# Seven products instead of eight for 13 of 22 gate/up pairs, and where their weight sums are kept

**Profiler page.** One profiled execution on the slowest core, in us unless ns is written; L12 is line 12 of the kernel. 1 busy time (PEld: TensorE's weight loads), 2 busy tenths in 40 slices (PEclk: granted clock), 3 DMA queues, 4 the chain that ended last, 5 costly groups with the idle time before them and its releaser, 6 DMA issues.

```text
span 2687.3 us, 37446 instructions
## 1 busy us (share of the span) xinstructions
PE 2642.6 (98%) x15123; PEld 2235.7 (83%) x15123; DVE 1821.6 (68%) x2738; ACT 1285.0 (48%) x1956; POOL 26.7 (1%) x45
## 2 busy tenths in 40 slices
PE   9989999999999999999999999999999999999998
PEld 8777888988777888987889888888777888888996
DVE  7885746656885746666657556899978844674664
ACT  6784423336784423344323334445688453442332
POOL 0000000000000000000000000000000000000000
PEclk9999999999999999999999999999999999999999
DMA  6303233334203223232232242222222422223322
GB/s 217 94 2 110 95 90 107 94 90 163 79 2 110 102 86 110 95 106 82 83 114 95 90 158 79 72 78 71 78 92 90 133 95 94 94 92 91 116 84 74
DMA packets 80429, 255.80 MB, mean 95 GB/s; under 512 B 9600, under 2 KB 12800, under 8 KB 79872
## 3 DMA queue, kind: packets, MB, share of 16 engines
q1 hardware_dynamic: 77744, 240.29, 27.7%
q0 software_dynamic: 2512, 13.11, 1.4%
HBM read 241.30 MB, written 8.39 MB: 93 GB/s over the span
## 4 chain that ended last, share of the span: by engine, by line
PE 89%; DVE 6%; ACT 4%; issue 1%; DMA 0%; DVEq 0%; SPq 0%; ACTq 0%
PE PS L1607 22%; PE PS L1608 22%; PE PS L1609 22%; PE PS L1636 4%; PE PS L1638 4%; PE PS L1637 4%; PE PS L1886 1%; DVE WLO L2419 1%; PE PS L1868 1%; ACT WHI L1974 1%; PE PS L1566 1%; PE PS L1655 1%; PE PS L1654 1%; PE PS L1656 1%; PE PS L1832 0%
## 5 line engine op out<-in xcount | busy, mean ns | idle before, releaser
L2419 DVE TENSOR_TENSOR WLO<-WR,WHI 128x1024 fp32r<-128x1024 f32 (+4 forms) x482 | 518.6, 1080 | 402.8 <-ACT WHI L1974 400.4
L1974 ACT CAST WHI<-WR 128x1024 fp32r<-128x1024 f32 (+4 forms) x482 | 448.4, 931 | 525.4 <-PE PS L1609 410.9
L1607 PE MATMUL PS<-HHI,WHI 128*128 128x512 f32 x1680 | 670.4, 399 | 0.9 <-ACT Z L2086 0.9
L1609 PE MATMUL PS<-HHI,WLO 128*128 128x512 f32 x1680 | 654.9, 390 | 0.0
L1608 PE MATMUL PS<-HLO,WHI 128*128 128x512 f32 x1680 | 654.9, 390 | 0.0
L1607 PEld LDWEIGHTS PS<-HHI,WHI 128*128 128x128 f32 x1680 | 315.9, 188 | 70.6 <-issue 5.0
L1609 PEld LDWEIGHTS PS<-HHI,WLO 128*128 128x128 f32 x1680 | 315.5, 188 | 66.9
L1608 PEld LDWEIGHTS PS<-HLO,WHI 128*128 128x128 f32 x1680 | 316.0, 188 | 66.1 <-issue 4.4
L1607 PE MATMUL PS<-FHI,WHI 128*128 128x512 f32 x693 | 269.6, 389 | 0.0
L1608 PE MATMUL PS<-FLO,WHI 128*128 128x512 f32 x693 | 269.6, 389 | 0.0
L1609 PE MATMUL PS<-FHI,WLO 128*128 128x512 f32 x693 | 269.6, 389 | 0.0
(11 more groups left out here) (434 smaller groups left out, 4426.3 us busy)
## 6 DMA issues: line engine op xcount, KB each, us to landing
WR<-in_stream SPq DMA_DIRECT2D x338, 512.0 KB, 3.3
WR<-in_stream SPq DMA_DIRECT2D x64, 384.0 KB, 3.0
WR<-in_stream SPq DMA_DIRECT2D x64, 320.0 KB, 2.9
xkeep<-X POOLq DMA_DIRECT2D x3, 2048.0 KB, 9.1
X<-xkeep POOLq DMA_DIRECT2D x24, 256.0 KB, 5.6
WR<-in_stream SPq DMA_DIRECT2D x16, 328.0 KB, 4.3
ROT<-RQ SPq DMA_DIRECT2D x40, 64.0 KB, 2.0
X<-in_xin SPq DMA_DIRECT2D x8, 256.0 KB, 5.7
```

Of the source, the lines that this page charges most:

```text
L1607: e.matmul(out, hi[:, i, :], xhi, start=first, stop=False)
L1609: t = e.matmul(out, lo[:, i, :], xhi, start=False, stop=final)
L1974: e.copy(hi, raw).then_inc(S["act_high"], 1)
L2419: e.tensor_tensor(lo, raw, hi.bitcast(F32), ALU.subtract).then_inc(S["dve_low"], 1)
```

**Timings so far.**

- time before, median (range of 3): 2689.13 us (2689.08 to 2689.93)
- the profiled execution: its time, its span: 2689.1 us, 2687.3 us
- TensorE matrix products, busy (share of the span): 2642.6 us (98%)
- VectorE, ScalarE, busy: 1821.6 us (68%), 1285.0 us (48%)
- mean granted TensorE clock (1 is full speed): 0.996

**Task.**

```python
def swiglu_ffn(x, w_in, w_out):               # stages 3 and 4, the second block
    g, u = jnp.split(x @ w_in, 2, axis=-1)
    return (jax.nn.silu(g) * u) @ w_out
...
h = rms_norm(x, norm_ffn_w[i])                # stages 1 and 2, the first block, i = 0 and 1
g = jnp.einsum("bld,df->blf", h, w_gate[i])
u = jnp.einsum("bld,df->blf", h, w_up[i])
x = x + jnp.einsum("blf,fd->bld", jax.nn.silu(g) * u, w_down[i])
```

**Change tried.** Pairs by seven are now 5, 6, 8, 9, 10, 11, 12, 14, 15, 17, 18, 20, 21; in the third stage 7 stands in place of 5, 6 and 8. That is 13 + 13 + 11 + 13 = 50 pairs in place of 4 x 9 = 36. Three of the four weight sums (`TS`, `THI`, `TLO`) have two sets each, used in turn. The fourth (`tsumb`, `thib`, `tlob`), used by the product `u` = 5, is made in the half slot of the low part (`WS` lies over `WLO`) and its high part in the half slot of `WHI`, which the seven products otherwise leave free; it waits for the slot to be released. The first product's copy (`P1`) has two buffers in turn, and the third product's copy goes to the other half of its PSUM bank. The table of durations by which the program's order is made is changed to match, and a raw slot is released by `tsumb`.

```diff
 DOWN = (((0, 6), (6, 5)), ((11, 6), (17, 5)))
-SEVEN = range(5, FT, 2)
+SEVEN = {f: ((5, 6, 8) if f != 2 else (7,)) + (9, 10, 11, 12, 14, 15, 17, 18, 20, 21) for f in range(4)}
 PRODUCTS = ((0, 0, True), (1, 0, True), (2, 0, True), (0, 1, False), (0, 0, False), (1, 0, False), (2, 0, False))
...
+def two_before(f, j):
+    i = SEVEN[f].index(j)
+    return SEVEN[f][i - 2] if i >= 2 else None
+
+
 class Order:
...
         m = NORM_FFN[f]
-        for pair in SEVEN:
+        for pair in SEVEN[f]:
             at_ = self.slots.index((gate, i, 0, DT, pair * P, P))
             self.pair_of[at_] = self.pair_of[at_ + 1] = (f, pair)
+            self.halved.add(at_ + 1)
         self.x["sv", f] = list(self.x_now)
...
             for j in part:
-                if j == SEVEN[0] - 1:
-                    self.spawn(self.weight_sums(f, j + 1))
-                if j in SEVEN and j + 2 in SEVEN:
+                if j + 2 in SEVEN[f]:
                     self.spawn(self.weight_sums(f, j + 2))
-                if j in SEVEN:
+                if j in SEVEN[f]:
                     self.seven(f, gate, up, i, up0, j)
...
         self.slot_of["seven", f, j] = slots
-        self.run(lambda: ("tlo", f, j, 1) in self.n)
         for u in range(7):
+            if u == 1:
+                self.run(lambda: ("tlo", f, j) in self.n)
+            elif u == 5:
+                self.run(lambda: ("tlob", f, j) in self.n)
             for r in range(4):
...
             yield 0.1
+        used = two_before(f, j)
+        if used is not None:
+            yield from self.added(("srow", f, used, 3, 3))
+            yield from self.until(("srow", f, used, 3, 3))
         yield self.add("tsum", f, j)
+        yield self.add("thi", f, j)
+        self.add("tlo", f, j)
+        while self.used + SPL <= last:
+            yield 0.1
+        yield self.add("tsumb", f, j)
         self.advance()
-        if j - 2 in SEVEN:
-            yield from self.until(("srow", f, j - 2, 5, 3))
-        for k in range(2):
-            self.add("thi", f, j, k)
-        for k in range(2):
-            yield ("thi", f, j, k)
-            self.add("tlo", f, j, k)
+        yield self.add("thib", f, j)
+        self.add("tlob", f, j)
...
     SLO = sb("SLO", 176, [4, 4, 256], F32R)
-    THI = sb("THI", 192, [4, T], F32R)
-    TLO = sb("TLO", 206, [4, T], F32R)
-    WT = sb("WT", 200, [2, T]), sb("WT2", 214, [2, T])
+    THI = sb("THI", 192, [2, 3, T], F32R)
+    TLO = sb("TLO", 206, [2, 3, T], F32R)
+    TS = sb("TS", 206, [2, 3, T])
+    WS = sb("WS", 48, [SPL, SLOT])
     SV = sb("SV", 192, [4, 256])
     SUMS = sb("SUM1", 196, [4, 256]), sb("SUM2", 206, [4, 256]), sb("SUM4", 210, [4, 256]), sb("SUM3", 200, [4, 256])
-    P1, Q5 = sb("P1", 72.75, [256]), sb("Q5", 218, [256])
+    P1 = sb("P1", 72.75, [256]), sb("P1B", 218, [256])
...
+    def first(f, j):
+
+        return P1[SEVEN[f].index(j) % 2][:, :]
+
+    def sums(f, j):
+
+        b = SEVEN[f].index(j) % 2
+        return (x[:, b, :, :].rearrange("p u c -> p (u c)") for x in (TS, THI, TLO))
+
     def block_weights(f, j, u):
...
             return hi[:, 4:8, :], lo[:, 4:8, :]
-        i = {1: 1, 2: 0, 3: 3, 5: 2}[u]
-        return (x[:, i, :].rearrange("p (r c) -> p r c", r=4) for x in (THI, TLO))
+        if u == 5:
+            hi, lo = weights(k_up)
+            return hi[:, 0:4, :], lo[:, 0:4, :]
+        i = {1: 1, 2: 0, 3: 2}[u]
+        return (x[:, SEVEN[f].index(j) % 2, i, :].rearrange("p (r c) -> p r c", r=4) for x in (THI, TLO))
...
                     elif u == 1:
-                        q.wait_ge(S["dve_xlow"], n["tlo", f, j, 1])
+                        q.wait_ge(S["dve_xlow"], n["tlo", f, j])
                         q.wait_ge(S["dve_xlow"], n["sslo", f, 3])
...
                     elif u == 5:
+                        q.wait_ge(S["dve_xlow"], n["tlob", f, j])
                         q.wait_ge(S["dve_gs"], n["pd", f, j])
...
                     q.wait_ge(S["pe_slot"], k - SPL + 1)
-                if k in o.pair_of and k - 1 in o.pair_of:
+                if k in o.halved:
                     hi, raw = hi[:, T:2 * T], raw[:, T:2 * T]
...
             elif kind == "thi":
-                f, j, k = a
+                f, j = a
+                total, hi, _ = sums(f, j)
                 q.wait_ge(S["dve_scale"], n["tsum", f, j])
-                if j - 2 in SEVEN:
-                    q.wait_ge(S["pe_prod"], o.product_end[f, j - 2, 5])
-                e.copy(THI[:, 2 * k:2 * k + 2, :].rearrange("p u c -> p (u c)"), WT[k][:, :, :].rearrange("p u c -> p (u c)")
-                       ).then_inc(S["act_xhigh"], 1)
+                e.copy(hi, total).then_inc(S["act_xhigh"], 1)
+            elif kind == "thib":
+                f, j = a
+                k = o.slot_of["seven", f, j][1]
+                q.wait_ge(S["dve_scale"], n["tsumb", f, j])
+                e.copy(WHI[:, k % SPL, 0:T], WS[:, k % SPL, 0:T]).then_inc(S["act_xhigh"], 1)
             elif kind == "snap":
...
                 q.wait_ge(S["pe_prod"], o.product_end[f, j, 2 * k])
-                if j - 2 in SEVEN:
-                    q.wait_ge(S["dve_gs"], n["cc", f, j - 2])
-                e.copy((P1, Q5)[k][:, :], PS[o.bank["seven", f, j, 2 * k]][:, HALVES[0]]).then_inc(S["act_uhi"], 1)
+                if k == 0 and two_before(f, j) is not None:
+                    q.wait_ge(S["dve_gs"], n["ww", f, two_before(f, j)])
+                bank = PS[o.bank["seven", f, j, 2 * k]]
+                e.copy(bank[:, HALVES[1]] if k else first(f, j), bank[:, HALVES[0]]).then_inc(S["act_uhi"], 1)
             elif kind == "uhi":
...
                     q.wait_ge(s_w[k % RAW], 16 * (k // RAW + 1))
-                q.wait_ge(S["dve_xlow"], n["tlo", f, j - 2, 1] if j - 2 in SEVEN else n["sslo", f, 3])
-                settle(e.tensor_tensor(WT[0][:, 0, :], gate[:, 0:T], up[:, 0:T], ALU.add))
-                e.tensor_tensor(WT[1][:, 0, :], up[:, 0:T], up[:, T:2 * T], ALU.add)
-                settle(e.tensor_tensor(WT[0][:, 1, :], WT[0][:, 0, :], up[:, T:2 * T], ALU.add))
-                e.tensor_tensor(WT[1][:, 1, :], WT[0][:, 1, :], gate[:, T:2 * T], ALU.add).then_inc(S["dve_scale"], 1)
+                used = two_before(f, j)
+                if used is None:
+                    q.wait_ge(S["dve_xlow"], n["sslo", f, 3])
+                else:
+                    q.wait_ge(S["pe_prod"], o.product_end[f, used, 3])
+                t1, t2, t4 = (TS[:, SEVEN[f].index(j) % 2, i, :] for i in range(3))
+                settle(e.tensor_tensor(t1, gate[:, 0:T], up[:, 0:T], ALU.add))
+                settle(e.tensor_tensor(t2, t1, up[:, T:2 * T], ALU.add))
+                e.tensor_tensor(t4, t2, gate[:, T:2 * T], ALU.add).then_inc(S["dve_scale"], 1)
+            elif kind == "tsumb":
+                f, j = a
+                k = o.slot_of["seven", f, j][1]
+                up, _, _ = slot_tiles(k)
+                q.wait_ge(S["pe_slot"], k - SPL + 1)
+                e.tensor_tensor(WS[:, k % SPL, 0:T], up[:, 0:T], up[:, T:2 * T], ALU.add).then_inc(S["dve_scale"], 1)
             elif kind == "tlo":
-                f, j, k = a
-                q.wait_ge(S["act_xhigh"], n["thi", f, j, k])
-                e.tensor_tensor(TLO[:, 2 * k:2 * k + 2, :].rearrange("p u c -> p (u c)"), WT[k][:, :, :].rearrange("p u c -> p (u c)"),
-                                THI[:, 2 * k:2 * k + 2, :].rearrange("p u c -> p (u c)").bitcast(F32), ALU.subtract
-                                ).then_inc(S["dve_xlow"], 1)
+                f, j = a
+                total, hi, lo = sums(f, j)
+                q.wait_ge(S["act_xhigh"], n["thi", f, j])
+                e.tensor_tensor(lo, total, hi.bitcast(F32), ALU.subtract).then_inc(S["dve_xlow"], 1)
+            elif kind == "tlob":
+                f, j = a
+                k = o.slot_of["seven", f, j][1]
+                _, hi, lo = slot_tiles(k)
+                q.wait_ge(S["act_xhigh"], n["thib", f, j])
+                e.tensor_tensor(lo[:, 0:T], WS[:, k % SPL, 0:T], hi[:, 0:T].bitcast(F32), ALU.subtract).then_inc(S["dve_xlow"], 1)
             elif kind == "pd":
...
                 q.wait_ge(S["dve_xlow"], n["flo", f, j - 2])
-                e.tensor_tensor(HF[:, j % 2, HALVES[0]], PS[o.bank["seven", f, j, 1]][:, HALVES[0]], P1[:, :], ALU.subtract
+                e.tensor_tensor(HF[:, j % 2, HALVES[0]], PS[o.bank["seven", f, j, 1]][:, HALVES[0]], first(f, j), ALU.subtract
                                 ).then_inc(S["dve_gs"], 1)
...
                 q.wait_ge(S["pe_prod"], o.product_end[f, j, 5])
-                settle(e.tensor_tensor(HF[:, j % 2, HALVES[1]], PS[o.bank["seven", f, j, 1]][:, HALVES[0]], P1[:, :], ALU.subtract))
+                settle(e.tensor_tensor(HF[:, j % 2, HALVES[1]], PS[o.bank["seven", f, j, 1]][:, HALVES[0]], first(f, j), ALU.subtract))
+                bank = PS[o.bank["seven", f, j, 0]]
```

(36 more changed lines are left out.)

**Predicted.** TensorE was taken to bound the gate and up columns of all four feed-forward stages. Savings of 11.8 and 7.8 us sum to 19.6 us, giving 2669.5 us; 4 us of new waits make 2674 us, 2667 to 2685 in 8 cases of 10.

**After the run.** The kernel now needs 0.53% more time.

| | before | after |
|---|---|---|
| time, median (range) | 2689.4 us (2689.08 to 2689.93, 4 runs) | 2703.69 us (2701.98 to 2705.31, 4 runs) |
| span of the profiled execution | 2687.3 us | 2703.5 us |
| TensorE products, busy | 2642.6 us | 2645.1 us |
| VectorE, ScalarE, busy | 1821.6 us, 1285.0 us | 1903.9 us, 1319.8 us |

The kernel became slower: ratio 1.0053, 95% interval 1.0035 to 1.0070. The profiled execution after the change is the slowest of its four (2705.31 us): in the spans of the two profiles the difference is 16.2 us, in the medians 14.3 us.

The account below looks back on a forecast made before the run.

Parts of the forecast that it names:

- The saving per pair: All four feed-forward stages: a pair by seven takes 10.07 us, saving 0.84 us; fourteen more take away 11.8 us.
- The wait in the third stage: Third stage's first pair by seven, pair 5: late weight sums cost 5.8 us and slow clock 2.0 us; 7.8 us saved.
- the 4 us allowed for new waits: Added VectorE pressure: weight chains start a whole pair ahead, so most stays hidden; 4 us of new TensorE waits allowed.
- The strongest way to the other side: VectorE falls behind in 26 pairs by seven directly following one; TensorE waits 1 us each; 2696 us; slower given 0.07.
- Load: Where two or three pairs by seven stand side by side, VectorE needs as long as TensorE's 10.07 us.
- The estimate that a pair by seven keeps VectorE busy for some 10 us: VectorE in a pair by seven: about 10.3 us before the change, estimated at 10.0 us after it.

**Why the prediction was wrong.**

The forecast was 2674 us, 15 us less than before; measured were 2703.7 us, 14 us more.

**The main cause.** A pair by seven is seven products, and its fourth waits until ScalarE has copied its first. In the kernel after, ScalarE makes this copy only behind the high part of the hidden columns (what a pair leaves for the down product) of the pair before. That one waits for VectorE's multiplication, and where two pairs by seven follow a pair by eight, the multiplication of the pair by eight stands behind the weight sums of the second of them, which fall due just then. So at pair 14 of the first stage the copy starts 4.80 us after the pair before has ended, where TensorE, after three products, wants it done at 4.31 us. There, and at nearly every pair by seven behind an eight, TensorE loses about 1.0 us, and up to 6.3 us at the first pair of a stage. In sum the pairs by seven lost 39.1 us in place of 11.1 us. With the copy put ahead of that high part, and of the low part that VectorE makes from it, and the same work on every engine, the kernel took 2669.2 us: 35.3 us of the span and 35.3 us of these losses went together.

**The saving per pair was right.** The prediction took 0.84 us less for each of 14 more pairs by seven, 11.8 us. After the change an undisturbed pair by seven takes 10.08 us and one by eight 10.91 us, and the account of the spans closes with 11.8 us.

**The wait in the third stage was taken too small, and it did go.** Predicted were 7.8 us at its first pair by seven. That pair lost 7.8 us, and the next pair by seven 3.6 us more that the prediction left out. After the change the stage's first pair by seven loses 0.2 us.

**The step that failed is the 4 us allowed for new waits.** The prediction said that the weight chains start a whole pair ahead, so that most of VectorE's extra work stays hidden, and looked only at the products that read the sums and at the subtraction that the sixth product waits for. Measured were 39.1 us of lost time, of which TensorE's products stood idle for 21.3 us. The sums themselves were in time: after the change no pair by seven has a wait for them in the profile's list of waits. What came late was work of the pair before, which shares VectorE's and ScalarE's order with the sums, and behind it the copy. The prediction had costed these two engines by busy time, and not by the order in which they take their work; the copy's own place, in the kernel before 2.47 us after a pair's end, done at 2.83 us and with 1.5 us to spare, could be read from the trace.

**The place was wrong too.** The strongest way to the other side was told as 1 us in each of the 26 pairs by seven that follow one directly, 2696 us. Its direction came true, its place did not: these 26 pairs lost 7.7 us, and the 20 that follow a pair by eight lost 31.4 us; all the waits of TensorE that the profile lists in pairs by seven, 21.3 us, are for the copy, ahead of the fourth product and not the sixth. Of those 26, 15 lost time, in nearly all of them 0.5 us each: in 14 the weight loads of the fourth product waited for the copy (0.25 us in most), and in all 15 the sixth product, which waits for the subtraction, started about 0.15 us late.

**Load was not the reason.** The estimate that a pair by seven keeps VectorE busy for some 10 us was near: in two sevens and an eight it is busy for 25.2 us, which less 4.5 us for the eight leaves 10.3 us each. But with all that work TensorE ran the same three pairs without a gap, in 31.05 us, once the copy stood first. With the new code and the 36 pairs of before the kernel took 2688.5 us, equal to before, so the new buffers and the sums kept in place of low parts cost nothing in sum. With the multiplication put ahead of the sums' low part and the fourth sum it took 2695.1 us: other parts of the sums came up in front of it.

The Trainium skill, "Perfetto Trace Analysis", section "DVE / Act Engine Instruction (TENSOR_ADD, Activation, etc)", says that an instruction waits for its semaphores in a wait queue before it moves on to execution, and that the profiler's record begins only when it executes. This case's trace agrees: at pair 14 of the first stage the product for the copy is recorded as ended at 469.58 us, the copy is recorded only from 472.79 us, and the 3.02 us of idle time that the profile shows on ScalarE stand ahead of the high part in front of it.

What stays open: why the first pairs of the first two stages lose 5.2 and 6.3 us and that of the fourth only 1.1 us was not tried by itself. The trace shows that the pair ahead is multiplied 5.76 and 5.75 us after its end in the first two stages and 3.13 us after it in the fourth, so the copy comes later by as much. The first two idle alike, 3.46 us each; they differ in the clock, whose granted mean over the 5.81 us behind the wait was 0.71 in the first stage and 0.50 in the second.

**What to carry to other kernels.**

An operation that the bottleneck engine waits for belongs ahead of everything in its engine's order that can be late and that nobody needs soon; here one such move was worth 34.5 us. When work is added to a helper engine, do not ask only whether its busy time still fits, but what each urgent operation will stand behind, and what that in turn waits for. Read the present slack of each such hand-over from the trace (here 1.5 us) and hold it against the longest block that the change can put in front of it (here 1.76 us for the low part of the sums and 0.68 us for the fourth sum).

**What the runs showed of the hardware.**

A wait costs TensorE more than its idle time. At the first pair by seven of the first stage it idled 3.46 us and the pair lost 5.2 us: in the stretch after the wait the granted clock was 0.71, so in part at 1.2 GHz, the lower of its two levels, where it had been 1.00. Without a lower clock the difference is small: at pair 14 of that stage, at a granted clock of 1.00, the products idled 0.75 us, the weight loads 0.95 us, and the pair lost 1.0 us. Over the kernel 21.3 us of listed waits of the products went with 39.1 us lost. The windows of the kernel after, ahead of the fourth product of the first pair by seven of the first stage and behind it:

```profile
310.00:316.19 6.19, 2.73 (x23) 2.53 (x22) 4.99 (x6) 3.68 (x7) 0.00 (x0) 1.00 0.50 179
316.19:322.00 5.81, 5.80 (x36) 5.81 (x37) 2.02 (x4) 1.55 (x3) 0.00 (x0) 0.71 0.40 140
```

TensorE's busy time did not show the saving: it rose by 2.5 us, from 2642.6 to 2645.1 us, with 11.8 us less work, and was 2628.9 us with the copy first. The Trainium skill, "Perfetto Trace Analysis", section "Identifying the Most-Contended Engine", says that the busy share of matrix products is not a good measure of how close a kernel is to its roofline, because they are pipelined. The runs here agree: the share was 98% in the kernel after (2645.1 of 2703.5 us) and 99% with the copy first (2628.9 of 2668.2 us), and the distances between starts gave the account that the busy time did not.
